# Weight strips computed in two halves over all output tiles, each half buffer refilled when its half is through

**Profile.** The page is one execution under the profiler, slowest core; times in us unless marked ns, Lnnn a source line. Parts: engine busy times, 40 slices in busy tenths (PEclk is TensorE's granted clock), DMA queues, the critical chain, the costliest instruction groups (busy, mean ns, idle before and its releaser), DMA issues.

```text
span 948.6 us, 13430 instructions
## 1 busy us (share of the span) xinstructions
PE 902.1 (95%) x5498; PEld 777.9 (82%) x5498; DVE 481.4 (51%) x679; ACT 419.5 (44%) x574; POOL 680.5 (72%) x380
## 2 busy tenths in 40 slices
PE   7999999999999999999899899899999999999998
PEld 5798988797799999998677687677677899999886
DVE  4469453343347522224549889556974342222333
ACT  4853357363264333334652454255435363333441
POOL 3898347776279999999599574940609879988884
PEclk8999999999999999999999999899999999999999
DMA  8765344355064555555484525440104545555541
GB/s 315 284 223 178 112 133 133 117 173 178 1 221 148 192 192 179 179 183 180 162 271 133 192 64 173 133 156 2 51 39 136 175 137 196 195 183 178 183 170 45
DMA packets 65795, 149.26 MB, mean 157 GB/s; under 512 B 4912, under 2 KB 10192, under 8 KB 65616
## 3 DMA queue, kind: packets, MB, share of 16 engines
q1 hardware_dynamic: 65744, 148.56, 46.8%
HBM read 147.50 MB, written 1.05 MB: 157 GB/s over the span
## 4 chain that ended last, share of the span: by engine, by line
PE 53%; POOL 21%; DVE 16%; ACT 4%; DMA 2%; issue 2%; POOLq 1%; SPq 0%; DVEq 0%; ACTq 0%
PE ps L1578 42%; POOL w_lo L582 21%; PE ps L1722 3%; ACT w_hi L622 2%; PE ps L1699 2%; DMA raw<-in_w_in 2%; PE ps L1708 1%; DVE xn L1296 1%; DVE arena L1303 1%; DVE arena L1288 1%; PE ps L1564 1%; DVE arena L953 1%; DVE arena L1097 1%; DVE xn L1468 1%; DVE small L1291 1%
## 5 line engine op out<-in xcount | busy, mean ns | idle before, releaser
L582 POOL TENSOR_TENSOR w_lo<-raw,w_hi 128x512 fp32r<-128x512 f32 (+2 forms) x370 | 674.5, 1861 | 218.4 <-ACT w_hi L622 210.6
L622 ACT ACTIVATE w_hi<-raw 128x1024 fp32r<-128x1024 f32 (+1 forms) x192 | 242.8, 1323 | 308.3 <-PE ps L1578 263.0
L1578 PE MATMUL ps<-w_hi,x_hi 128*128 128x512 f32 (+1 forms) x672 | 267.4, 398 | 14.1 <-POOL w_lo L582 11.8
L1578 PE MATMUL ps<-w_lo,x_hi 128*128 128x512 f32 (+1 forms) x672 | 261.9, 390 | 0.0
L1578 PE MATMUL ps<-w_hi,x_lo 128*128 128x512 f32 (+1 forms) x672 | 261.5, 389 | 0.0
L1578 PE MATMUL ps<-x_hi,w_hi 128*128 128x256 f32 x704 | 202.0, 287 | 3.2 <-POOL w_lo L582 2.8
L1578 PE MATMUL ps<-x_lo,w_hi 128*128 128x256 f32 x704 | 199.1, 283 | 0.0
L1578 PE MATMUL ps<-x_hi,w_lo 128*128 128x256 f32 x704 | 199.1, 283 | 0.0
L1578 PEld LDWEIGHTS ps<-w_hi,x_hi 128*128 128x128 f32 x672 | 127.2, 189 | 51.0 <-POOL w_lo L582 16.2
L1578 PEld LDWEIGHTS ps<-w_hi,x_lo 128*128 128x128 f32 x672 | 127.2, 189 | 26.5
L1578 PEld LDWEIGHTS ps<-w_lo,x_hi 128*128 128x128 f32 x672 | 127.3, 189 | 23.3
(11 more groups left out here) (256 smaller groups left out, 812.3 us busy)
## 6 DMA issues: line engine op xcount, KB each, us to landing
raw<-in_w_in SPq DMA_DIRECT2D x35, 1024.0 KB, 5.4
raw<-in_w_up SPq DMA_DIRECT2D x32, 1024.0 KB, 5.3
raw<-in_w_down SPq DMA_DIRECT2D x32, 1024.0 KB, 4.9
raw<-in_w_xkv SPq DMA_DIRECT2D x8, 1024.0 KB, 5.2
raw<-in_w_out SPq DMA_DIRECT2D x8, 1024.0 KB, 4.9
raw<-in_w_xq SPq DMA_DIRECT2D x4, 1024.0 KB, 5.1
raw<-in_w_xo SPq DMA_DIRECT2D x4, 1024.0 KB, 4.9
raw<-in_w_o_a SPq DMA_DIRECT2D x3, 1024.0 KB, 6.0
```

The source lines that it names most:

```text
L582: x = nc.gpsimd.tensor_tensor(LO[s % 2][:, 2048 * q + d0:2048 * q + d1], RAW[n % 3][:, d0:d1], HI[s % 2][:, 2048 * q + d0:2048 * q + d1].b ...
L622: nc.scalar.activation(HI[s % 2][:, 2048 * q + c0:2048 * q + c1], RAW[n % 3][:, c0:c1], ACT.Copy).then_inc(hi_done, 1)
L1578: last = T.matmul(dst, l, r, start=start and i == 0, stop=stop and i == 2)
```

**Starting point.**

- time, median of 3 runs: 952.23 us (951.01 to 952.69)
- the profiled execution: 950.76 us, span 948.6 us, mean granted clock 0.989
- busy, share of the span: PE 95%, PEld 82%, POOL 72%, DVE 51%, ACT 44%
- HBM traffic: 148.6 MB by the loads' queue, 157 GB/s over the span
- chain that ended last: PE 53%, POOL 21%, DVE 16%, ACT 4%

**Computes.**

```python
# first block
u = rms_norm(h, g_mix) @ w_in                    # 1024 x 3072
y = concat([diff_attention(...), stick_breaking_attention(...)])
h = h + y @ w_out                                # 1024 x 1024
h = h + cross_attention(rms_norm(h, g_cross), rms_norm(mem, g_mem), w_xq, w_xkv, w_xo)
a = square(relu(rms_norm(h, g_mlp) @ w_up))      # 1024 x 4096
h = h + a @ w_down                               # 4096 x 1024
x = rms_norm(h, g_final)
# second block
proj = _rmsnorm(x, norm1_g) @ w_in_2             # 1024 x 6308
mixed = sigmoid(g_ma) * (y_a @ w_o_a) + sigmoid(g_mb) * (y_b @ w_o_b)
x = x + mixed @ w_out_2
x = x + square(relu(_rmsnorm(x, norm2_g) @ w_up_2)) @ w_down_2
```

**Change tried.** All strips but the first and the last of each row group go in two passes: first the first half of the weight rows for all output tiles, then the second half. Partial sums of all tiles stay open in PSUM in between; where two tiles share a bank, only the first one starts it. The wait for the second half of w_lo moves to the middle of the strip. A new semaphore `half_done` is raised there, and ScalarE refills the first half of a weight buffer on it, the second half still on `strip_done`. Waits for transposed inputs (`fill_waits`) move with the order of the steps. In ScalarE's program the weight copies for strips IN2 + 8 and IN2 + 10 now stand ahead of the root chains next to them (IN2 is the first strip of the second block).

```diff
--- before.py
+++ after.py
@@ -221,6 +221,7 @@
         idle_ready = sem("idle_ready")
         hg_ready, hg_var, h_scaled = sem("hg_ready"), sem("hg_var"), sem("h_scaled")
         strip_done = sem("strip_done")
+        half_done = sem("half_done")
         evac_done = sem("evac_done")
         tb_done = sem("tb_done")
         tb_hi = sem("tb_hi")
@@ -364,6 +365,16 @@
                 d["evac"] = evacs
                 for b in banks:
                     pair_user[b] = evacs
+
+
+        HALVED = [s for s, d in enumerate(strips) if s and not d.get("last")]
+
+        def weights_free(eng, s, part):
+
+            if part == 0 and s in HALVED:
+                eng.wait_ge(half_done, HALVED.index(s) + 1)
+            else:
+                eng.wait_ge(strip_done, s + 1)
 
 
         BANKED = [s for s, d in enumerate(strips) if d.get("last")]
@@ -612,11 +623,11 @@
 
                 assert s == strip_n[0]
                 strip_n[0] += part != 0
-                if s >= 2 and part != 1:
-                    act.wait_ge(strip_done, s - 1)
                 for q, n in enumerate(half_of[s]):
                     if part is not None and q != part:
                         continue
+                    if s >= 2:
+                        weights_free(act, s - 2, q)
                     raw_wait(act, n)
                     for c0, c1 in pieces(q, halves[n][1]):
                         nc.scalar.activation(HI[s % 2][:, 2048 * q + c0:2048 * q + c1], RAW[n % 3][:, c0:c1],
@@ -820,15 +831,15 @@
             hi(IN2 + 7)
             act.wait_ge(evac_done, strips[IN2 + 5]["evac"])
             head_squares(3, QB, 12)
+            hi(IN2 + 8)
             head_roots(3, 12)
-            hi(IN2 + 8)
             act.wait_ge(cs_arg, 1)
             nc.scalar.activation(scb[:, :], scb[:, :], ACT.Exp).then_inc(cs_exp, 1)
             hi(IN2 + 9)
             act.wait_ge(evac_done, strips[IN2 + 6]["evac"])
             head_squares(4, KB, 12)
+            hi(IN2 + 10)
             head_roots(4, 12)
-            hi(IN2 + 10)
             hi(IN2 + 11)
             for n in range(U_A, NU):
                 exps(n)
@@ -1575,7 +1586,8 @@
                 pairs = [(xh, wh), (xh, wl), (xl, wh)] if not w_stationary else [(xh, wh), (xl, wh), (xh, wl)]
                 for i, (x, w) in enumerate(pairs):
                     l, r = (w, x) if w_stationary else (x, w)
-                    last = T.matmul(dst, l, r, start=start and i == 0, stop=stop and i == 2)
+                    last = T.matmul(dst, l, r, start=start and i == 0, stop=stop and i == 2,
+                                    skip_group_check=w_stationary)
                 return last
 
             def steps_of(s):
@@ -1583,7 +1595,9 @@
                 m = strips[s]["mode"]
                 outer = NT if m == "tok" else 4
                 inner = 4 if m in ("acc", "down", "mixed") else KT
-                return [(o, k) for o in range(outer) for k in range(inner)]
+                parts = 2 if s in HALVED else 1
+                inner //= parts
+                return [(o, inner * z + k) for z in range(parts) for o in range(outer) for k in range(inner)]
 
             def strip(s, first=0, last=None, fill_waits={}, i=None):
 
@@ -1614,7 +1628,7 @@
                 for n_step, (o, k) in enumerate(steps[first:last]):
                     if n_step in fill_waits:
                         pe.wait_ge(tb_evac, fill_waits[n_step])
-                    if first + n_step == (2 if m in ("acc", "down", "mixed") else 4):
+                    if first + n_step == (len(steps) // 2 if s in HALVED else 2 if m in ("acc", "down", "mixed") else 4):
                         pe.wait_ge(lo_done, at(los(half_of[s][1]), 8))
                     if m == "tok":
                         c = 2048 * (k // 4) + w * (k % 4)
@@ -1625,7 +1639,7 @@
                         c = 2048 * (k // 4) + w * (k % 4) + P * o
                         dst = PS[:, 512 * b0 + S * o:512 * b0 + S * o + S]
                         x = three(dst, xh[:, S * k:S * k + S], xl[:, S * k:S * k + S],
-                                  hi_[:, c:c + P], lo_[:, c:c + P], k == 0, k == KT - 1, True)
+                                  hi_[:, c:c + P], lo_[:, c:c + P], k == 0 and o % 2 == 0, k == KT - 1, True)
                     else:
                         t, n = o // 2, o % 2
                         c = 1024 * k + 512 * n
@@ -1639,6 +1653,8 @@
                                   hi_[:, c:c + 512], lo_[:, c:c + 512], start, stop, False)
                         if d["last"] and k == 3 and o < 3:
                             x.then_inc(bank_done, 1)
+                    if s in HALVED and first + n_step == len(steps) // 2 - 1:
+                        x.then_inc(half_done, 1)
                 if last == len(steps):
                     x.then_inc(strip_done, 1)
 
@@ -1725,7 +1741,7 @@
 
             def row_strips(s):
 
-                strip(s, fill_waits={0: tb[0] - 3, 8: tb[0] - 1})
+                strip(s, fill_waits={0: tb[0] - 3, 4: tb[0] - 1})
                 pe.wait_ge(tb_evac, tb[0])
                 strip(s + 1)
 
@@ -1871,7 +1887,7 @@
 
             pe.wait_ge(up_evac, 8)
             fill(6)
-            strip(IN2, fill_waits={0: tb[0] - 2, 8: tb[0]})
+            strip(IN2, fill_waits={0: tb[0] - 3, 4: tb[0] - 1, 8: tb[0]})
             for c in range(1, 4):
                 strip(IN2 + c)
             dst = tb_bank()
```

**Outcome.** Change in run time: -1.1%.

The changed kernel takes 940.44 us (median; 937.29 to 944.68) against 951.62 us for the kernel before, measured beside it: ratio 0.989, 95% interval 0.9869 to 0.9911, 11.2 us faster. The forecast was 939 us in a range of 934 to 946.5 us. The total came near, but the pieces had other sizes, and a loss that the sum left out took some of them back. The profiled execution took 942.38 us, its span 940.2 us.

A forecast was written before the change was run, and what follows sets the result against it. TensorE was taken to bound the kernel, busy 95% of the span. Gains of 4.3 (MLPs), 7.2 (strip IN2+10) and 2 us (other waits) sum to 13.5 us: 952.2 becomes about 939 us, range 934 to 946.5 us.

The forecast's parts named there:

- TensorE's waits for w_lo are what the change can remove.: Whole span: TensorE waits for GpSimd's residues w_lo 14.6 us in 23 waits, 21.6 us on the weight-load side; these can go.
- Both MLPs give 3 to 6 us, say 4.3.: Two MLP stages: one w_lo wait per pair of strips goes, over 4 us of slack remains; gain 4.3 us together.
- Strip IN2+10 gives 7.2 us.: Second block: weight copy ahead of the root chain removes a 3.44 us wait; matmuls end at 602.7 us, 7.2 us earlier.
- Of the other waits I count 2 us; VectorE's chain absorbs the rest.: At the start and around 470 to 500 us: 2 us gained; VectorE's chain holds 490 to 600 us.
- the way to a slower kernel: Moved copies delay VectorE's chain some 4 us each, earlier GpSimd work slows VectorE in the MLPs: 955 us; slower, chance 0.03.
- The range, 934 to 946.5 us.: Whole kernel: upper end if VectorE or ScalarE takes back half of the IN2+10 gain.

**Why the prediction was right on the time, and where steps of it missed.**

The main cause: each strip now goes through the first half of its weight rows for all output tiles and wants the second half only after half of its matmuls. With that order alone, the refill and the weight copies left as before, the kernel took 937.3 us against 950.5 us, 13.3 us faster. The changed kernel as a whole is 11.2 us faster (951.6 to 940.4 us). That the forecast of 939 us came so near is partly luck: two gains were larger than forecast and one smaller, and a loss that the sum did not hold took some 3.5 us back.

- **"TensorE's waits for w_lo are what the change can remove."** Right. They fell from 14.6 to 4.1 us of matmul time. The counts of matmuls and of the other engines' working instructions and the bytes are the same.
- **"Both MLPs give 3 to 6 us, say 4.3."** Right in mechanism, a little small. A pair of up and down strips went from 22.87 to 22.42 us, 0.45 us for each of seven pairs in each MLP, which would be 6.3 us for both. I had taken a value between the wait on the matmul side (1.5 us for seven pairs, 0.21 us each) and that on the weight-load side (3.1 us, 0.44 us each). The weight-load side was the true price. In an "up" strip matmuls start 0.12 us apart and each is shown as 0.28 us long, so a wait of 0.21 us, counted from an end to a start, leaves out 0.16 us. As stages the MLPs gave 3.2 and 2.0 us, 5.2 us together. In each, two VectorE operations ahead of the first strip (L1013, in the broadcast of the norm's factors) took 3.2 us together beside GpSimd's work, 1.1 us before, and the lead fell by 0.5 us over them. A small slip of the text besides: a "down" strip too wanted its second half after an eighth of its steps (2 of 16), not after a quarter.
- **"Strip IN2+10 gives 7.2 us."** The size was nearly right. From the matmuls just ahead of the strip (594.64 and 588.23 us, 6.4 us ahead) to the transposes of K (609.93 and 597.40 us, 12.5 us ahead) the lead of TensorE grew by 6.1 us. It could not grow further, since TensorE there waits 0.93 us for VectorE, which was only 2.6 us ahead (599.79 and 597.19 us). The reason that I gave was wrong in one half. I credited the weight copies that now stand ahead of ScalarE's root chain. With them put back the changed kernel took 940.7 us instead of 940.4 us: they add nothing to the new order that can be measured. Alone, in the kernel before, they gave 4.7 us (946.4 against 951.1 us). The hole had two cures and the change applied both. Part of its price was the clock: behind the wait of 3.44 us the granted clock was 0.50 (1.2 GHz, the lower level) for 5.4 us, and 12 matmuls took 5.3 us, nearly as long as 24 at the full clock (5.4 us).
- **"Of the other waits I count 2 us; VectorE's chain absorbs the rest."** Too small at the start, where the lead was 3.6 us at the first MLP. It had reached 2.7 us by 64 us of the old time, in a stage in which GpSimd works nearly without a pause. In the second block the lead did not grow ahead of strip IN2+10 (6.8 us at its opening, 6.4 us just before the strip), as forecast.
- **What the prediction left out: the early refill.** It named earlier GpSimd work that slows VectorE only in the way to a slower kernel, and there only for the MLPs. It happened mainly outside them. ScalarE fills half buffers sooner, GpSimd's residues then run back to back for 20 to 30 us, and three VectorE operations that met them stood until the stream's end: 11.44, 6.78 and 6.14 us where the kernel before shows 0.7 to 1.8 us. The first cost nothing that lasted: at strip IN2+13 the lead was 12.0 us, against 11.7 us with the refill late. The row strips behind it lost 5.6 us of lead, 3.7 of them directly to the operation of 6.78 us and 1.9 to TensorE's clock, which was granted at 0.51 for some 5 us behind the pauses. With the early refill alone taken out the kernel took 936.4 us, 4 us less than the changed one; the two ratios to the kernel before, 0.9852 and 0.989, have intervals that touch (up to 0.9877, from 0.9869), so the size is uncertain. The eight executions with the early refill, with the weight copies moved or not, took 937.3 to 944.7 us, the eight without it 936.1 to 939.5 us. In the trace the long operations of the row strips are gone and the 5.6 us with them. That the early refill is the cause rests on this removal; an unbroken stream of GpSimd alone is not enough, as the last section shows. With GpSimd made to wait for VectorE at three places these operations took 2.41, 1.86 and 2.73 us, and four of six executions took 933.6 to 936.6 us.
- **The range, 934 to 946.5 us.** Its upper end does not follow from the reason given for it: half of the gain of strip IN2+10 taken back is 3.6 us, which makes about 942 us.

Taken together: without the early refill the change gives 14.7 us (951.1 to 936.4 us), a little more than the 13.5 us of my sum, and the difference to the 11.2 us measured, some 3.5 us, is what the early refill takes back. The slack that the early refill adds was not wanted: in the MLPs the waits are gone without it, at the same 22.42 us.

The Trainium skill, "SBUF — State Buffer", section "SBUF: two separate sides", says that a VectorE instruction with two SBUF inputs and a GpSimd instruction that reads SBUF contend for a shared pair of ports, and that whichever starts first has it "for the whole instruction" while the other blocks. The short delays agree: where an operation of 0.69 us met GpSimd operations of 1.25 us, it took 1.24 to 1.60 us. The long ones do not: VectorE stood behind five GpSimd instructions at 713 us and behind eight at 478 us. Here the measurement decides.

**What to carry to other kernels.**

Order the products so that a half buffer is wanted as late as possible before you buy slack with earlier refills: here the order alone gave at least the whole gain (13.3 us against 11.2 us), and the earlier refill cost some 3.5 us, since it put the work of an engine off the critical path beside another engine's critical operations. When several parts of a change treat the same wait, try each alone; their gains don't add up. Price a TensorE wait by its weight-load row (here 0.44 us against 0.21 us, and 0.45 us came back), and look at what the clock does behind it.

**What the runs showed of the hardware that I had not expected.**

- VectorE can stand for a whole stream of GpSimd operations. Operations with two SBUF inputs took 11.44, 6.78 and 6.14 us, and of a pair with one SBUF tensor and a per-partition factor one alone took most of 12.84 us, each to within about 2 us of the end of a stream of 20 to 30 us. What decides between this and a delay of one GpSimd operation stays open. With the copies put back an operation at 712.89 us took 6.78 us, and one at 743.73 us, 15 us into a stream of 20.94 us, took 1.76 us. Neither the length nor the age of the stream alone decides it: with the order of the products alone the operation that took 11.44 us met an even longer stream, 20 us after its start, and took 2.72 us (GpSimd's row, then VectorE's):

```profile
459.62 51.10 POOL L590 TENSOR_TENSOR w_lo<-raw,w_hi 128x512 fp32r<-128x512 f32 x36 [11.02 <-ACT w_hi L630]
479.87 2.72 DVE L1296 TENSOR_TENSOR arena<-arena,gain 128x1536 f32<-128x1536 f32 x1
```

- The executions of one program can fall into two groups, and such an operation can account for a member of the slower one. With the three waits for VectorE, executions took 933.6 to 936.6 us or 945.7 to 947.5 us, and the one of the second group that was profiled holds a TensorE wait of 10.1 us behind such an operation. The changed kernel's own spread, 937.3 to 944.7 us against 950.3 to 952.7 us before, may have the same cause; that is not shown, as only one of its executions was profiled.
